# Block masks of the rotary heads: two 32-row matmuls on different row groups, ahead of the scores

## What was changed

`esel` and `maskT` hold the mask rows twice, at partitions 0 to 15 and 32 to 47. In a masked step the two mask matmuls come first, each of 32 rows (the first on partitions 0 to 31, the second on 32 to 63), and open the accumulation of their banks; the two score matmuls follow and close it. `maskv` is 48 columns wide in place of 32 and is written twice; the transposes and their copies from PSUM are 48 partitions high.

```diff
-maskv = new("maskv", [128, 9, 32], BF16)
+maskv = new("maskv", [128, 9, 48], BF16)
 # pe_maskT
-ins = pe.transpose(out=psb[0:32, BANK[i], ...], in_=maskv[:, t, :], identity=identb[:])
+ins = pe.transpose(out=psb[0:48, BANK[i], ...], in_=maskv[:, t, :], identity=identb[:])
 # pe_qk
+        if masked:
+
+            for t in range(2):
+                pe.matmul(ps[:, b + t, 0:SQ], lhsT=esel[32 * t:32 * t + 32, blk * 128:blk * 128 + 128], rhs=maskT[p % 2][32 * t:32 * t + 32, SQ * s:SQ * (s + 1)], start=True, stop=False)
         for t in range(2):
 
             c0 = 130 if blk == 4 * s and t else 0
-            ins = pe.matmul(ps[:, b + t, c0:SQ], lhsT=kT[...], rhs=qT[...], start=True, stop=not masked)
-            if masked:
-                ins = pe.matmul(ps[:, b + t, 0:SQ], lhsT=esel[:, blk * 128:blk * 128 + 128], rhs=maskT[p % 2][:, SQ * s:SQ * (s + 1)], start=False, stop=True)
+            ins = pe.matmul(ps[:, b + t, c0:SQ], lhsT=kT[...], rhs=qT[...], start=not masked, stop=True)
         ins.then_inc(s_S, 1)
 # the chosen blocks, DVE
-        dve.tensor_scalar(out=maskv[:, :, 0:16], in0=gm[:], scalar1=-1.0, scalar2=-NEGM, op0=ALU.add, op1=ALU.mult).then_inc(s_maskv, 1)
+        for t in range(2):
+            ins = dve.tensor_scalar(out=maskv[:, :, 32 * t:32 * t + 16], in0=gm[:], scalar1=-1.0, scalar2=-NEGM, op0=ALU.add, op1=ALU.mult)
+        ins.then_inc(s_maskv, 1)
 # dve_maskT
-        dve.tensor_copy(out=m[0:32, ...], in_=psb[0:32, BANK[i], ...])
+        dve.tensor_copy(out=m[0:48, ...], in_=psb[0:48, BANK[i], ...])
 # host constants
     for b in range(16):
         esel[b, b, :] = 1.0
+        esel[32 + b, b, :] = 1.0
```

More of the change, by code:

```diff
@@ L256, in build_program @@
     ksumb = new("ksumb", [128, 16], BF16)
-    gm = new("gm", [128, 9, 16], F32); m8 = new("m8", [128, 9, 8], F32); maskv = new("maskv", [128, 9, 32], BF16)
+    gm = new("gm", [128, 9, 16], F32); m8 = new("m8", [128, 9, 8], F32); maskv = new("maskv", [128, 9, 48], BF16)
     Cc = new("Cc", [128, 8, 32], F32); eref = new("eref", [128, 8, 4], F32); kbias = new("kbias", [128, 4, 8], F32)
@@ L676, in pe_maskT @@
         for t in range(4 * idx, 4 + 5 * idx):
-            ins = pe.transpose(out=psb[0:32, BANK[i], 128 * (t - 4 * idx):128 * (t - 4 * idx) + 128], in_=maskv[:, t, :], identity=identb[:])
+            ins = pe.transpose(out=psb[0:48, BANK[i], 128 * (t - 4 * idx):128 * (t - 4 * idx) + 128], in_=maskv[:, t, :], identity=identb[:])
         ins.then_inc(s_unit, 1)
@@ L753, in pe_qk @@
             pe.wait_ge(s_const2, 64 if p < 12 else 80)
+        if masked:
+            for t in range(2):
+                pe.matmul(ps[:, b + t, 0:SQ], lhsT=esel[32 * t:32 * t + 32, blk * 128:blk * 128 + 128], rhs=maskT[p % 2][32 * t:32 * t + 32, SQ * s:SQ * (s + 1)], start=True, stop=False)
         for t in range(2):
             c0 = 130 if blk == 4 * s and t else 0
-            ins = pe.matmul(ps[:, b + t, c0:SQ], lhsT=kT[p % 2][:, (2 * blk + t) * 128:(2 * blk + t) * 128 + 128], rhs=qT[p % 2][:, SQ * s + c0:SQ * (s + 1)], start=True, stop=not masked)
-            if masked:
-                ins = pe.matmul(ps[:, b + t, 0:SQ], lhsT=esel[:, blk * 128:blk * 128 + 128], rhs=maskT[p % 2][:, SQ * s:SQ * (s + 1)], start=False, stop=True)
+            ins = pe.matmul(ps[:, b + t, c0:SQ], lhsT=kT[p % 2][:, (2 * blk + t) * 128:(2 * blk + t) * 128 + 128], rhs=qT[p % 2][:, SQ * s + c0:SQ * (s + 1)], start=not masked, stop=True)
         ins.then_inc(s_S, 1)
@@ L1329, in dve_maskT @@
             dve.wait_ge(s_mclr, 2)
-        dve.tensor_copy(out=m[0:32, 512 * idx:512 * idx + 512], in_=psb[0:32, BANK[i], 0:512]).then_inc(s_mT, 1)
+        dve.tensor_copy(out=m[0:48, 512 * idx:512 * idx + 512], in_=psb[0:48, BANK[i], 0:512]).then_inc(s_mT, 1)
         if idx:
-            dve.tensor_copy(out=m[0:32, 1024:NQ], in_=psb[0:32, BANK[i], 632:640]).then_inc(s_mT, 1)
+            dve.tensor_copy(out=m[0:48, 1024:NQ], in_=psb[0:48, BANK[i], 632:640]).then_inc(s_mT, 1)
     def dve_fix(n):
```

## What the kernel has to compute

```python
kmean = jnp.mean(kb.astype(jnp.float32), axis=3)
gate = jnp.einsum('bhtd,bhnd->bhtn', q.astype(jnp.float32), kmean)
gate = jnp.where(past[None, None], gate, NEG)
_, top_idx = lax.top_k(gate, k_sel)          # k_sel = 3
...
s_sel = jnp.einsum('bhcd,bhcnld->bhcnl', qi, ks).astype(jnp.float32) * SCALE
s_sel = jnp.where(ok[..., None], s_sel, NEG)
...
p = jax.nn.softmax(jnp.concatenate([s_sel, s_own], axis=-1), axis=-1)
```

## Where the time went without the edit

| | before |
|---|---|
| median of 3 runs | 2779.95 us |
| profiled execution, its span | 2776.5 us |
| spans of the 8 cores | 2764.3 to 2776.5 us |
| TensorE busy | 2641.5 us (95%), 24340 matmuls |
| VectorE busy | 1405.7 us (51%) |
| ScalarE busy | 1274.9 us (46%) |
| chain that ended last: TensorE | 89% |

### Profiler output for the unedited kernel

How to read it: one execution, slowest core, us unless ns; L and a number is a source line. 1 busy time by engine, 2 the same in 40 slices (tenths; PEclk the granted TensorE clock), 3 DMA queues, 4 the chain that set the end, 5 groups by cost and what they waited for, 6 DMA issues and landing times.

```text
span 2776.5 us, 65715 instructions; the slowest of 8 cores (2764.3 to 2776.5 us)
## 1 busy us (share of the span) xinstructions
PE 2641.5 (95%) x24340; PEld 1975.4 (71%) x24340; DVE 1405.7 (51%) x2560; ACT 1274.9 (46%) x2391; POOL 557.1 (20%) x357
## 2 busy tenths in 40 slices
PE   4779999999999999999999999899999999999996
PEld 3567777777777777777777666588888888854442
DVE  5765665445344444356656721467677666720004
ACT  7973444455555555554434534544444444422211
POOL 1011221001001100012211057631111111124223
PEclk9889999999999999999999999999999999999998
DMA  8853322122112211033222475256444444454453
GB/s 247 248 148 104 103 88 84 50 80 95 50 51 80 81 45 39 29 107 107 91 92 76 131 271 175 73 167 210 152 152 151 145 147 152 136 190 174 180 197 140
DMA packets 82121, 349.81 MB, mean 126 GB/s; under 512 B 9744, under 2 KB 26384, under 8 KB 55184
## 3 DMA queue, kind: packets, MB, share of 16 engines
q1 hardware_dynamic: 81808, 345.60, 37.6%
HBM read 324.76 MB, written 20.81 MB: 124 GB/s over the span
## 4 chain that ended last, share of the span: by engine, by line
PE 89%; ACT 3%; DVE 3%; issue 3%; DMA 1%; SPq 1%; POOL 0%; ACTq 0%; DVEq 0%; POOLq 0%
PE ps L976 23%; PE ps L649 19%; PE ps L658 16%; PE ps L992 10%; PE ps L779 5%; PE ps L757 5%; PE ps L903 4%; PE ps L759 2%; ACT sb_xt L1099 2%; PE ps L786 1%; PE ps L1001 1%; PE ps L865 1%; PE ps L883 1%; DVE sb_h L1558 1%; DVE sb_dacc L1379 1%
## 5 line engine op out<-in xcount | busy, mean ns | idle before, releaser
L1379 DVE TENSOR_TENSOR sb_dacc<-sb_P,sb_dacc 128x516 f32<-128x516 bf16 x576 | 436.6, 758 | 340.1 <-ACT sb_P L1068 235.2
L658 PE MATMUL ps<-sb_wv,sb_xnT 128*128 128x128 bf16 x8192 | 507.1, 219 | 2.4 <-POOL sb_wv L524 2.3
L649 PE MATMUL ps<-sb_xnT,sb_wk 128*128 128x512 bf16 x2048 | 492.7, 382 | 2.2 <-DVE sb_xnT L1402 2.2
L658 PEld LDWEIGHTS ps<-sb_wv,sb_xnT 128*128 128x128 bf16 x8192 | 482.1, 98 | 16.3 <-issue 4.4
L649 PEld LDWEIGHTS ps<-sb_xnT,sb_wk 128*128 128x128 bf16 x2048 | 199.4, 98 | 194.8 <-issue 10.6
L1230 ACT ACTIVATE sb_y<-sb_t,sb_convb,sb_convw 128x512 f32<-128x512 f32 x176 | 143.3, 814 | 360.4 <-DVE sb_t L1527 360.2
L757 PE MATMUL ps<-sb_q,sb_kT 128*128 128x258 bf16 (+1 forms) x1280 | 272.8, 270 | 11.2 <-ACT sb_P L1062 6.5
L1062 ACT ACTIVATE sb_P<-ps 128x516 bf16<-128x516 f32 x288 | 172.3, 599 | 204.9 <-PE ps L759 185.0
L992 PE MATMUL ps<-sb_aT,sb_wd 128*128 128x512 bf16 x1232 | 266.1, 379 | 0.0
L779 PE MATMUL ps<-sb_P,sb_V 128*128 128x258 bf16 (+1 forms) x1280 | 242.9, 271 | 4.5 <-DVE sb_P L1350 3.9
L536 POOL TENSOR_TENSOR sb_cs<-sb_kbf,sb_cs 128x512 f32<-128x512 bf16 (+1 forms) x96 | 103.8, 1081 | 600.4 <-ACT sb_kbf L1031 586.2
(11 more groups left out here) (171 smaller groups left out, 3614.2 us busy)
## 6 DMA issues: line engine op xcount, KB each, us to landing
sb_ws<-wup SPq DMA_DIRECT2D x88, 1024.0 KB, 5.8
sb_stage<-wh SPq DMA_DIRECT2D x48, 1024.0 KB, 5.1
sb_ws<-wdn SPq DMA_DIRECT2D x64, 704.0 KB, 6.3
sb_cs<-csk SPq DMA_DIRECT2D x64, 512.0 KB, 3.4
sb_xt<-xr SPq DMA_DIRECT2D x28, 1024.0 KB, 7.5
sb_ws<-wo SPq DMA_DIRECT2D x16, 1024.0 KB, 6.4
sb_cs<-csq SPq DMA_DIRECT2D x32, 258.0 KB, 3.1
sb_hT<-xh SPq DMA_DIRECT2D x4, 2064.0 KB, 32.7
```

What stands on the lines that cost most here:

```text
L649: ins = pe.matmul(ps[:, BANK[i], 0:n], lhsT=w[:, kc, :], rhs=xnT[:, kc, c0:c0 + n], start=(kc == 0), stop=(kc == KC - 1))
L658: ins = pe.matmul(ps[:, BANK[i], 128 * t:128 * t + 128], lhsT=xnT[:, kc, c0:c0 + 128], rhs=wvv[:, kc, :], start=(kc == 0), stop=(kc == KC ...
L1379: dve.tensor_tensor(out=dacc[:], in0=P[:], in1=dacc[:], op=ALU.add).then_inc(s_da, 1)
```

## Expected

The prediction took TensorE to bound the kernel where the change acts. Each masked step pays 0.18 us for shape changes and gains 0.11 by overlap; 288 x 0.07 = 20 us more gives 2800 us, within 2746 to 2838.

## Measured

New time over old: 1.0077, so slower.

| | before | after |
|---|---|---|
| median | 2778.88 us (4 runs) | 2800.39 us (4 runs) |
| ratio | | 1.0077, 95% interval 1.0062 to 1.0092 |
| profiled execution, its span | 2776.5 us | 2799.7 us |
| first to last score matmul, core 3 | 213.7 to 1598.8 us | 213.4 to 1622.4 us |

In some executions of every kernel here the cores of one die, or of both, show a lower granted clock and take longer (3247.74 us before, 3001.39 us after): the medians count them, the ratios and intervals do not.

What follows compares the result with a forecast made beforehand.

Steps and rivals of the forecast that it cites:

- TensorE bounds the stage: Stretches with rotary heads: TensorE busy 112.14 of 115 and 197.69 of 200 us, so its savings or additions reach the end almost whole.
- The pair overlaps and saves one slot of 0.11 us a step: Masked steps: two masks on separate row groups and banks run together, 288 x 0.11 = 32 us off.
- A change of shape costs about 0.09 us each way: Masked steps: switching between full and narrow rows, twice a step, costs 0.18 us a step, taken from the 32-column transposes.
- Net 0.07 us a step: Masked steps: each pays 0.18 us and gains 0.11, so 288 x 0.07 = 20 us more.
- The second writing of the mask: VectorE, 0.30 us eight times: off the path, at most 1 us shows in front of the first head.
- The strongest other way: Masked steps: row groups change without emptying the array and pairs overlap, 2780 - 32 = 2748 us; chance 0.3.
- the worse one: Masked steps: the array empties and pairs do not overlap, 52 us more, 2832 us; chance 0.2 for this or worse.

## Review

### Why the prediction was right in direction and time, and where it was off

The main cause: a masked step (two mask and two score matmuls) now changes the shape in which TensorE's array is used twice, from 128 rows to 32 and back, and each change costs TensorE about 0.105 us; running the two mask matmuls at once returns 0.11 us. Net, a step that had no other wait grew from 0.66 to 0.76 us (median), in a stage where TensorE sets the pace, and 288 such steps made the kernel 21.5 us slower (ratio 1.0077, interval 1.0062 to 1.0092). With the mask matmuls on all 128 rows and nothing else changed back, the step was 0.66 us again and the kernel took 2782.81 us; with masks and scores by turns, four changes of shape in a step, it was 1.08 us and 2890.73 us.

- TensorE bounds the stage, so what its sequence gains or loses reaches the end almost whole: held. On core 3 the masked steps together took 23.9 us more and the stage took 23.9 us more. Both profiles have TensorE at 89% of the chain that ended last, and the granted clock stayed at its upper level (1.00 before and 0.99 after of 2.4 GHz in 1200 to 1400 us).
- The pair overlaps and saves one slot of 0.11 us a step, 32 us in all: held. With both masks on one row group (the same 32 rows of the array) the kernel took 2830.7 us in the one execution on which this rests, 30 us more than with two groups, and the step 0.11 us more. The Trainium skill, "TensorE: Matmul & The Clock Gate", section "Measured speedup vs the span model", states that matmuls on different tiles of the array take one duration plus about 4 ns for each further one. This trace agrees: two mask matmuls start 3 ns apart and last 0.282 us together, one alone 0.279 us (medians).
- A change of shape costs about 0.09 us each way: right in kind, and too small. This term was taken from the transposes of 32 columns, the only narrow instruction in the trace before, and nothing showed that narrow rows cost what narrow columns do. A full matmul that follows a full one starts 0.11 us behind it, one of another shape 0.20 to 0.22 us, and the slot behind a change is another 0.01 us longer. Two changes cost 0.21 us and four 0.42, so 0.105 each in place of 0.09. The Trainium skill, "TensorEngine Tiling (Array Packing)", section "Key Properties", states: "Changing tiling mode (not just tile) drains the TensorE". The traces agree on where the cost falls: it is paid at a change of shape, and two masks on different row groups start 3 ns apart. That the array has to empty is not shown. At a change the weight load is no longer ahead of its matmul (4 ns instead of 108 to 112 ns), and a load takes 0.09 to 0.10 us, which is about what a change costs; no run tells the time of emptying from that of a load that is not hidden.
- Net 0.07 us a step, 288 steps, 20 us: the net was too small, 0.10 us by the medians. 288 x 0.10 would be 29 us, and the stage lost 23.9 on core 3. In 250 of 286 steps the growth is whole. The other 36 became 1.3 us shorter together; 34 of them had been longer than 0.76 us before, so another wait was already in them and took the change in. The prediction has no term for such steps. The small net and the missing term offset each other: the forecast of 2800 us met the measured 2800.39 us closer than its terms deserve, and that closeness is luck.
- The second writing of the mask costs at most 1 us, in front of the first head: nothing measured speaks against it. VectorE needs 0.51 us instead of 0.30 for it. TensorE's waits ahead of the mask transposes come to 1.7 to 2.4 us on a core before (all heads together) and 1.9 to 2.9 us after. The kernel with full rows, which keeps the doubled mask and the new order, took 1.0013 times the time before (interval 1.0001 to 1.0024), 0.3 to 6.7 us more; whether more of that than these waits is the mask's or the order's was not taken apart.
- The strongest other way, no cost between shapes and 2748 us: did not come. Nor did the worse one, a cost of shape and no overlap, 2832 us; that is what the kernel with both masks on one row group took (2830.7 us).

### What to carry to other kernels

Packing two small matmuls on row groups between full ones saved one slot and paid for two changes of shape. Here a slot of 258 columns is 0.11 us and two changes are 0.21 us, so a pair loses. If each further packed matmul saved a slot too, which no run here shows, three would about break even and four would gain (an estimate from these two figures: 3 x 0.11 - 0.21 = 0.12 us a group), if that many banks are free at once. Count the changes of shape in the program order first, and don't read the gain from the busy time of the packed group. It fell by 60 us here while the kernel lost 21, and 32 of the 60 came from the order alone: with full rows side by side the mask matmuls were busy for 110.3 us instead of 142.2, and no step had become shorter.

### What the runs showed of the hardware that was not expected

- The cost of a change is about the same in each direction and simply adds up: 0, 2 and 4 changes in a step gave 0.66, 0.87 and 1.08 us without overlap.
- A narrow weight load on the row group that the running narrow matmul uses is still hidden behind it (starts 0.12 us apart, the load 0.11 us ahead), as full loads are (0.11 us apart). In these runs the loads that were not hidden were those of another shape than the matmul before them and, with two row groups, the second mask's, whose matmul starts 3 ns after the first mask's.
- Weight loads of 32 rows take about as long as those of 128: 91 ns median against 96.
